# Residual sums and the output projection moved onto TensorE's own order: a two-layer hybrid decoder step

### What is the reference?

```python
xp = layer_norm(ALPHA * xp + mixer(xp) , ln_mix_g[l], ln_mix_b[l])      # mixer ends in concat(...) @ w_out
xp = layer_norm(ALPHA * xp + moe(xp, ...), ln_ffn_g[l], ln_ffn_b[l])
# moe: scores = sigmoid(x @ w_router); two experts of one group per token
#      y = gate0 * expert_a(x) + gate1 * expert_b(x)
```

### What was edited?

Mixing, on PE: the copy by POOL goes, and the products read `yT` in place. The loops over tiles are written out. In layer 0 the products of tiles 0 and 1 begin with pieces 0 to 2 and 4 to 6 once the mixer's last product is copied out of PSUM, and take pieces 3 and 7 when they are there. In layer 1 tile 0's product is laid in five parts between the steps of the ninth `body` of the sample attention. The router's weights, padded to 32 columns, become stationary in the four column groups of the array, each of which sums two of the eight pieces; ACT copies the four partial sums (`lgp`), and a product with a fold matrix adds them. On DVE, `(sx - mean) * gain` and `* rstd + bias` replace the division's shift, ACT's step, and gain and bias. SP's load of the second expert's weights waits for the last product (`m_mm`) and not for the last copy (`m_st`).

Joining: ACT makes the matrices ALPHA times identity (once) and gate times identity (two for each tile); PE multiplies them with `xres`, `y1` and `y2` and sums in PSUM (`add_up`); DVE takes moments and both LayerNorm steps from there; POOL only gathers. Gathers and residual loads of tile t+3 wait for `f_sum` of tile t.

The diff, cut:

```diff
-        wr = keep("wr", [P, KD, EXPERTS])
+        wr = keep("wr", [P, KD, QS])
...
+            lgp = yst[:, 0, 0, :]
...
+            dg = ex0[:, 0:6 * P].rearrange("p (s k c) -> p s k c", s=3, k=2)
+            alphas = ex0[:, 6 * P:7 * P]
...
-                if s == 1:
-                    sp.wait_ge(sem("m_st"), 9 * l + NT)
+            for t in range(NT):
+                store(t, t % 3)
+                if t + 3 < NT:
+                    sp.dma_start(xres[:, t % 3, :], x[rows(t + 3), :]).then_inc(sem(f"n_in_x{t % 3}"), 16)
+                if t == 7:
+                    sp.wait_ge(sem("m_mm"), 9 * l + NT)
                     load_w1(sp, l * EXPERTS + 1, 1)
...
-        def pool_mix(pool, l):
-            u = f"m{l}_"
-            with pool.Fori(0, 3) as i:
-                for s in range(3):
-                    t = i * 3 + s
-                    pool.wait_ge(sem("m_mm"), 9 * l + t + 1)
-                    nc.gpsimd.tensor_copy(yst[:, s, :, :], yT[:, :, rows(t)]).then_inc(sem("m_st"), 1)
...
+        def mix_bank(t):
+            return 2 - t % 2 * 2
+        def mix_piece(t, n, ks, first, last):
+            for k in ks:
+                ins = nc.tensor.matmul(PS[:, mix_bank(t) + n, :], yT[:, k, t * P:(t + 1) * P], wo[:, k, n * 512:(n + 1) * 512],
+                                       start=(first and k == ks[0]), stop=(last and k == ks[-1]))
+            return ins
...
+            def route_partial(t):
+                pe.wait_ge(sem("n_tpo"), 1 + 18 * l + t + 1)
+                for k in range(KD):
+                    g = k % 4
+                    ins = nc.tensor.matmul(PS[g * QS:(g + 1) * QS, 6, 0:P], wr[:, k, :], xts[:, k, :], start=(k < 4), stop=(k >= 4))
+                ins.then_inc(sem("m_rp"), 1)
...
+                pe.wait_ge(sem("m_lp"), 9 * l + t + 1)
                 pe.wait_ge(sem("m_lg"), 1 + 9 * l + t)
+                nc.tensor.matmul(PS[:, 7, 0:EXPERTS], lgp, cst[:, C_FOLD:C_FOLD + EXPERTS], start=True, stop=True).then_inc(sem("m_rm"), 1)
+            def multiply(t):
+                pe.wait_ge(sem("m_ps"), 9 * l + t + 1)
+                if l == 1 and t == NT - 1:
+                    pe.wait_ge(sem("d_yt"), 2)
+                ks = list(range(KD))
+                mix_piece(t, 0, ks[0:2], True, False)
+                if t > 1:
+                    route(t - 2)
+                mix_piece(t, 0, ks[2:], False, True)
+                mix_piece(t, 1, ks[0:4], True, False)
+                turn(t - 1)
+                mix_piece(t, 1, ks[4:], False, True).then_inc(sem("m_mm"), 1)
+                route_partial(t - 1)
+            if l == 0:
+                pe.wait_ge(sem("in_wo"), 32)
+                pe.wait_ge(sem("z_out"), 5 + 60)
+                pe.wait_ge(sem("yb_done"), 3)
+                early, late = [0, 1, 2, 4, 5, 6], [3, 7]
+                for t in range(2):
+                    for n in range(2):
+                        mix_piece(t, n, early, True, False)
+                pe.wait_ge(sem("yb_done"), 4)
+                for t in range(2):
+                    for n in range(2):
+                        ins = mix_piece(t, n, late, False, True)
+                        if t == 1 and n == 0:
+                            turn(0)
+                    ins.then_inc(sem("m_mm"), 1)
+                route_partial(0)
+            else:
+                multiply(1)
+            for t in range(2, NT):
+                multiply(t)
+            route(NT - 2)
+            turn(NT - 1)
+            route_partial(NT - 1)
+            route(NT - 1)
...
+            for t in range(NT):
+                root(act, 18 * l + t)
+                act.wait_ge(sem("n_tp"), 18 * l + t + 1)
+                part(act)
+                nc.scalar.activation(xts[:, :, :].rearrange("p (a b) c -> p a (b c)", a=2), PS[:, 4:6, :], ACT.Copy).then_inc(sem("n_tpo"), 1)
+                act.wait_ge(sem("m_rp"), 9 * l + t + 1)
+                part(act)
+                nc.scalar.activation(lgp, PS[:, 6, 0:P], ACT.Copy).then_inc(sem("m_lp"), 1)
+                act.wait_ge(sem("m_rm"), 9 * l + t + 1)
+                part(act)
+                nc.scalar.activation(logits[:, t, :], PS[:, 7, 0:EXPERTS], ACT.Copy).then_inc(sem("m_lg"), 1)
...
+                moments(dve, D, sx)
+                dve.wait_ge(sem("n_var"), 18 * l + t + 1)
+                dve.wait_ge(sem(f"n_out{s}"), 16 + 96 * l + t // 3 * 16)
+                if t >= 3:
+                    dve.wait_ge(sem("n_tp"), 18 * l + t - 3 + 1)
+                part(dve)
+                D(nc.vector.scalar_tensor_tensor(xn[:, s, :], sx[:, :], mv[:, 0:1], lng, ALU.subtract, ALU.mult))
+                dve.wait_ge(sem("n_sd"), 18 * l + t + 1)
+                D(nc.vector.reciprocal(rstd[:, :], sd[:, :]))
+                nc.vector.scalar_tensor_tensor(xn[:, s, :], xn[:, s, :], rstd[:, :], lnb, ALU.mult, ALU.add).then_inc(sem("n_ln"), 1)
...
+                if t + 3 < NT:
+                    sp.wait_ge(sem("f_sum"), 9 * l + t + 1)
+                    sp.dma_start(xres[:, t % 3, :], xm[l][(t + 3) * P:(t + 4) * P, :]).then_inc(sem(f"n_in_x{t % 3}"), 16)
                 sp.wait_ge(sem("n_ln"), 18 * l + 9 + t + 1)
...
+            for t in range(NT):
+                if t >= 3:
+                    pool.wait_ge(sem("f_sum"), 9 * l + t - 3 + 1)
...
+        def pe_ffn(pe, l):
+            def add_up(t):
+                s = t % 3
+                pe.wait_ge(sem(f"n_in_x{s}"), 96 * l + 48 + t // 3 * 16 + 16)
+                pe.wait_ge(sem("f_diag"), 9 * l + t + 1)
+                if t >= 2:
+                    pe.wait_ge(sem("f_free"), 9 * l + t - 2 + 1)
+                part(pe)
+                for n in range(2):
+                    nc.tensor.matmul(PS[:, 2 - t % 2 * 2 + n, :], alphas, xres[:, s, n * 512:(n + 1) * 512], start=True, stop=False)
+                pe.wait_ge(sem(f"f_g{s}"), 96 * l + t // 3 * 32 + 32)
+                for n in range(2):
+                    for k, y in enumerate((y1, y2)):
+                        ins = nc.tensor.matmul(PS[:, 2 - t % 2 * 2 + n, :], dg[:, s, k, :], y[:, s, n * 512:(n + 1) * 512], start=False, stop=(k == 1))
+                ins.then_inc(sem("f_sum"), 1)
...
+            for t in range(NT):
+                add_up(t)
+                if t > 0:
+                    turn(t - 1)
+            turn(NT - 1)
...
+            A(AC(alphas, ident, ACT.Copy, scale=ALPHA))
+            def diagonals(t):
+                if t >= 3:
+                    act.wait_ge(sem("f_sum"), 9 * l + t - 3 + 1)
+                A(AC(dg[:, t % 3, 0, :], ident, ACT.Copy, scale=gate[:, t, 0:1]))
+                AC(dg[:, t % 3, 1, :], ident, ACT.Copy, scale=gate[:, t, 1:2]).then_inc(sem("f_diag"), 1)
...
+            for t in range(NT):
+                s, bank = t % 3, 2 - t % 2 * 2
+                dve.wait_ge(sem("f_sum"), 9 * l + t + 1)
+                for h in range(2):
+                    D(nc.vector.bn_stats(stat[:, h, :], PS[:, bank + h, :]))
+                nc.vector.bn_aggr(mv[:, :], stat[:, :, :].rearrange("p a b -> p (a b)")).then_inc(sem("n_var"), 1)
...
+                halves = lambda x: x.rearrange("p (a b) -> p a b", a=2)
+                nc.vector.scalar_tensor_tensor(halves(xn[:, s, :]), PS[:, bank:bank + 2, :], mv[:, 0:1], halves(lng), ALU.subtract, ALU.mult
+                                               ).then_inc(sem("f_free"), 1)
+                dve.wait_ge(sem("n_sd"), n0 + t + 1)
+                D(nc.vector.reciprocal(rstd[:, :], sd[:, :]))
+                dve.wait_ge(sem("f_free"), 9 * l + t + 1)
+                nc.vector.scalar_tensor_tensor(xn[:, s, :], xn[:, s, :], rstd[:, :], lnb, ALU.mult, ALU.add).then_inc(sem("n_ln"), 1)
...
+                ks = list(range(KD))
+                if last:
+                    pe.wait_ge(sem("in_wo"), 64)
+                    pe.wait_ge(sem("o_yc"), 4)
+                    pe.wait_ge(sem("a_yt"), 2 + 32)
+                    pe.wait_ge(sem("m_ps"), 9 + 1)
+                    pe.wait_ge(sem("d_cta"), 80)
+                    pe.wait_ge(sem("d_ctd"), 80)
+                    mix_piece(0, 0, ks[0:3], True, False)
...
+                if last:
+                    mix_piece(0, 0, ks[3:6], False, False)
...
+                if last:
+                    mix_piece(0, 0, ks[6:], False, True)
+                    mix_piece(0, 1, ks[0:2], True, False)
...
+                if last:
+                    mix_piece(0, 1, ks[2:5], False, False)
...
+            mix_piece(0, 1, [5, 6, 7], False, True).then_inc(sem("m_mm"), 1)
...
-            pool_mix(pool, 0)
...
-            pool.wait_ge(sem("d_yt"), 2)
-            pool_mix(pool, 1)
```

192 lines of the change are left out of this document (39 added, 153 removed).

### What did one profiled run look like?

The page is one execution under the profiler, slowest core; times in us unless marked ns, Lnnn a source line. Parts: engine busy times, 40 slices in busy tenths (PEclk is TensorE's granted clock), DMA queues, the critical chain, the costliest instruction groups (busy, mean ns, idle before and its releaser), DMA issues. The chain is left out here.

```text
span 2523.2 us, 52781 instructions
## 1 busy us (share of the span) xinstructions
PE 2084.0 (83%) x20808; PEld 1366.3 (54%) x20809; DVE 1052.1 (42%) x1958; ACT 510.0 (20%) x918; POOL 408.0 (16%) x494
## 2 busy tenths in 40 slices
PE   5999979949999992499678999899898499899840
PEld 3666635436666672266445555666455366567530
DVE  1333323342222225469997555444233422222237
ACT  1322311100000003232224555233111000000012
POOL 0000000002222224255300000000000122122124
PEclk9999989969999996599888999899899699999975
DMA  6111241337868735511202000454413368746835
GB/s 205 43 34 34 75 160 67 134 137 266 325 257 331 298 132 175 176 42 34 80 18 100 6 6 0 164 210 160 159 67 142 134 226 328 281 169 230 339 133 191
DMA packets 148587, 382.74 MB, mean 152 GB/s; under 512 B 11592, under 2 KB 71128, under 8 KB 146472
## 3 DMA queue, kind: packets, MB, share of 16 engines
q1 hardware_dynamic: 110160, 276.55, 29.6%
q0 software_dynamic: 16480, 82.77, 9.0%
q10 hardware_dynamic: 21880, 22.55, 2.7%
HBM read 336.83 MB, written 45.00 MB: 151 GB/s over the span
## 5 line engine op out<-in xcount | busy, mean ns | idle before, releaser
L299 PE MATMUL PS<-xT,W 128*128 128x352 f32 x960 | 287.0, 462 | 28.7 <-ACTq L308 28.7
L511 PE MATMUL PS<-wo,yst 128*128 128x512 f32 x576 | 259.0, 604 | 17.0 <-POOL yst L489 15.1
L299 PEld LDWEIGHTS PS<-xT,W 128*128 128x128 f32 x960 | 183.4, 191 | 130.7 <-ACTq L308 28.3
L772 PE MATMUL PS<-xT,yst 128*32 128x256 f32 x3648 | 213.9, 386 | 29.6 <-DVE yst L843 19.2
L1024 PE MATMUL PS<-xT,W 128*128 128x352 f32 (+1 forms) x672 | 204.2, 467 | 32.7 <-ACT qT L1099 21.2
L843 DVE STREAM_TRANSPOSE yst<-yst 128x256 f32<-128x256 f32 x150 | 66.8, 445 | 361.1 <-PE PS L772 343.2
L783 PE MATMUL PS<-w,yst 128*32 128x256 f32 x3360 | 203.4, 379 | 13.0 <-DVE yst L858 12.6
L818 ACT ACTIVATE yst<-PS 128x128 f32<-128x128 f32 x150 | 41.7, 278 | 805.0 <-PE PS L772 708.9
L772 PEld LDWEIGHTS PS<-xT,yst 128*32 128x32 f32 x3648 | 142.7, 112 | 91.2 <-issue 41.4
L1024 PEld LDWEIGHTS PS<-xT,W 128*128 128x128 f32 (+1 forms) x672 | 127.4, 190 | 109.3 <-issue 45.3
L511 PEld LDWEIGHTS PS<-wo,yst 128*128 128x128 f32 x576 | 109.0, 194 | 143.3 <-issue 143.3
(11 more groups left out here) (346 smaller groups left out, 2661.9 us busy)
## 6 DMA issues: line engine op xcount, KB each, us to landing
xT<-in_w_exp_in SPq DMA_DIRECT2D x24, 2048.0 KB
w<-in_w_exp_out SPq DMA_DIRECT2D x22, 2048.0 KB
yT<-in_w_exp_in SPq DMA_DIRECT2D x20, 2048.0 KB
wo<-in_w_exp_in SPq DMA_DIRECT2D x20, 2048.0 KB
xrn<-in_w_exp_out SPq DMA_DIRECT2D x10, 2048.0 KB
yb<-yst ACTq DMA_DIRECT2D x150, 128.0 KB
W<-in_w_in_even SPq DMA_DIRECT2D x20, 512.0 KB, 3.9
xm<-xrn SPq DMA_DIRECT2D x18, 512.0 KB, 2.9
```

The costliest lines, as they stand in the source:

```text
L299: ins = nc.tensor.matmul(PS[:, n % 5, 0:CW], W5[:, p, k, :], xT[:, k, c * CW:(c + 1) * CW], start=(k == 0), stop=(k == KD - 1))
L511: ins = nc.tensor.matmul(PS[:, (t % 2) * 2 + n, :], yst[:, s, k, :], wo[:, k, n * 512:(n + 1) * 512], start=(k == 0), stop=(k == KD - 1))
L772: ins = nc.tensor.matmul(PS[q * GR:(q + 1) * GR, 0, 0:2 * P], xtb[:, k, :], w1[s][:, k, q * 2 * P:(q + 1) * 2 * P], start=(k == 0), stop=( ...
```

### What were the times without the change?

| what | us |
|---|---|
| median of three runs | 2531.3 |
| the three runs | 2525.4 to 2532.14 |
| the profiled execution: its time | 2525.24 |
| its span in the trace | 2523.2 |

### What was expected?

PE was taken to bound mixing, DVE joining. Terms -18.6 - 14.4 - 16.0 - 17.9 = -66.9 us gave 2458 for the profiled execution's 2525.24, 2464 on the median; forecast 2460, range 2446 to 2486.

### Faster or slower?

Run time went down by 3.1%.

The changed kernel takes 2449.45 us (median of four runs, 2446.73 to 2453.16) against 2529.91 of the kernel before (2525.40 to 2532.14): a ratio of 0.9685, 95% interval 0.9666 to 0.9704, some 80 us less. A second set of five runs gave 2449.07 and 0.9684 (0.9671 to 0.9697). The forecast was 2460 with a range of 2446 to 2486: right in sign, inside the range, and 10.5 us too cautious.

What follows compares the result with a forecast made beforehand.

Steps and rivals of the forecast that it cites:

- Mixing, layer 0: Mixing stage of layer 0, from its first product to the last logits: -18.6 us in all.
- The start: Layer 0 mixing up to tile 2's begin: 371.5 instead of 381.51, -10.0 us (-12.5 at full clock).
- The way from tile 2 to tile 8's product: Mixing, tile 2's begin to tile 8's end: 107.5 us instead of 113.1, -5.6 a layer.
- The end: Mixing's last tile: shorter LayerNorm chain and cheaper router at half clock, -3 us a layer.
- Mixing, layer 1: Layer 1 mixing: tile 2 begins at 1820.8 instead of 1828.3; with the later parts -16.0 us in all.
- the rival in which the early starts give nothing: Mixing, both layers: tile 0's LayerNorm, behind late residual loads, holds PE; +17, 2477 us; chance 0.05.
- That of the column groups: Mixing's router: column groups gain nothing through mode changes and weight loads; +14, 2474 us; chance 0.08.
- Joining, layer 0: Layer 0 joining: PE sets the pace at 6.04 us a tile, last norm at 1029.6 instead of 1044.03, -14.4.
- Joining, layer 1: Layer 1 joining: 5.5 us a tile between PE's and DMA's pace, ending 2496.0 against 2513.85, -17.9.
- The DMA rival: Joining, both layers: DMA sets the pace at 6.3 to 7 us a tile; 2468 to 2480 us; chance 0.12.
- The half-clock rival: Joining: PE stays at half clock, +35 and +21 us instead of -32.3; 2548 us; chance 0.05.
- experts that move: Expert stages, left alone by the diff: forecast change 0; any move would show the prediction wrong.

Runs made afterwards that it cites:

- `one_gather`: Changed kernel whose joining gathers only the first expert's row and uses it in both products; joining took 62.8 and 56.9 us.
- `no_alpha`: Changed kernel whose joining leaves out the two products with the scaled residual; 2446.39 us, joining 56.7 and 58.9 us.
- `pool_tail`: Changed kernel with one tiny GpSimd memset added behind the last tile's norm; 2453.00 us, ratio 0.9706.
- `warm_join`: Changed kernel whose joining does the second tile's residual products and four unread products before the first gathers' wait; 2450.15 us, ratio 0.9673.

### Why was the prediction right, and where it was off?

**Mixing, layer 0: right.** PE began at 334.14 (334.6 forecast), the first norm stood at 364.70 (365.0), the stall was 4.63 (4.4), the transposes behind it took 1.97 as taken from the earlier trace rows. The last logits moved by 18.6, as forecast, but that this fits to a tenth is luck, for errors cancel. The start brought 10.9 for 10.0, since the half-clock part behind the stall was shorter (tile 2 at 370.62, not 371.5). The way from tile 2 to tile 8's product brought 4.4 for 5.6, the period being 15.61 and not 15.43, because the product loses 0.19 beside the column groups, a term that the sum did not have. The end brought 3.3 for 3. The router's own 0.72 was forecast as 0.74.

**Mixing, layer 1: right in total.** -14.1 and -16.1 in two executions for -16.0. From the mixer's last copy on, mixing took 140.9 us instead of 163.0, -22.1 where the sum has -16.0 - 5.3 = -21.3; the mixer took 8.0 and 6.2 longer for the 5.3 that the ninth body was to grow by. The residual reached DVE 7.5 us behind the mixer's last copy (0.9 + 6.7 forecast), the stall was 3.43 (3.8). But the clock stayed up through that stall, the transposes took 1.09 and not 1.97; it fell in the pieces behind them (5.29 for eight instructions, 5.6 forecast).

**The early starts.** The forecast of 10.0 and 7.4 was for the whole turn. Removing them gives back only 8.8 together: the rest comes from dropping POOL's copy and the loops (5.7 in layer 0), which the sum had not set apart. So the rival in which the early starts give nothing was priced too high, at 17 for 8.8. That of the column groups was priced right, at 14.

**Joining, layer 0: right, 1.6 too cautious.** The period was 6.02 (6.04). The term that was too large is the first sum: it took 5.51 where the sum had all eight instructions at half clock (6.9).

**Joining, layer 1: right in sign, 4.2 too cautious.** Of these, 1.1 is once more the first sum (5.76 for 6.9) and 0.3 DVE's last chain (4.5 for 4.85). The other 8 x (5.5 - 5.15) = 2.8 are the step that failed, DMA's price. I divided 248 GB/s by a share of 0.74 and took 335 as the ceiling, 6.3 us a tile, and put 5.5 between that and PE's 5.19. The changed kernel moved 385 GB/s on average over 31 us. The share of busy time at a low rate was no measure of the ceiling: by the same division the trace of `one_gather` (289 GB/s at 0.84) gives 344, that of `no_alpha` in layer 0 (360 at 0.91) 396. The prediction had a better row before it, where 408 and 420 GB/s were moved at mixing's start, and read only the clock from it. The DMA rival, at 6.3 us and more in both layers, did not come; as a mechanism it stands close behind PE in layer 1.
The Trainium skill, page Perfetto Trace Analysis, section Roofline, gives about 435 GB/s for a core's 16 DMA engines when it has the memory to itself. The traces come near it, with 385 over 31 us here and 420 over 2 us in the earlier trace rows; four pieces of 0.52 MB at 435 GB/s are an estimate of 4.8 us a tile.

**The half-clock rival** did not come: the clock was 0.97 and 0.96 over joining, where it had been 0.50, and 1.00 from the end of the first sum on. As argued, sums without pauses kept the clock; `no_alpha` shows that pauses of 0.5 us at every tile do not bring it down either (layer 0), while its waits of 3.82 and 2.26 us were each followed by 0.50 (layer 1).
The page TensorE: Matmul & The Clock Gate of the Trainium skill, section on HAM oscillation, has bursts that wait for DMA start slow every time. In the changed kernel that holds for the first burst of each layer, behind 6.1 and 6.8 us of waiting (5.51 and 5.76 for eight instructions); the later ones have no wait.

**The end: missing.** 6.2 us were not in the sum. My working ended at the last norm and took the way from there to the end as fixed. It hung on POOL, whose last instruction the change moved from 2511 to 2430 us. A row for what follows the last norm would have shown it: the drain stands in the trace of before.

**The sum.** With this term and the two of joining (6.2 + 4.2 + 1.6 = 12.0), and less what layer 1's mixing (1.9) and routing and experts (4.8 + 0.4) gave back, 66.9 becomes 71.8, the difference of the traces. On the medians the difference is 80, as the execution of before that was profiled was quicker than its median; the sum itself would have been 2464 on the median, and the 2460 that was forecast had no working of its own. The prediction named experts that move as a sign that it was wrong: they took 4.5 us longer in the first trace, which the spread of 423.5 to 431.1 between executions can hold, so that this sign says nothing either way.

What is shown and what is argued: joining, its tail, the router and the early starts were each taken back or run alone. POOL's copy is read from the start of the first product, and the new LayerNorm steps in mixing and the changed wait before the load of the second expert's weights were not tried by themselves.

### What carries over to other kernels?

When a step leaves an engine, look at what else that engine did last: here POOL's closing work was the end of the program, worth a seventh of what the new joining gave in all (6.2 of 44). When one engine's load is cut, price the next two limits from work that runs near their ceiling, not by scaling a share; three kernels, without the one load, the other and both, tell the order of the limits. And after an early start, ask what the first consumer waits for: moving the first transposes behind work that was ready anyway was worth 12 us, more than the early starts themselves.

### What did the hardware show that was not expected?

- GpSimd's closing drain lasted 9.1 to 9.2 us behind a plain instruction (2513.85 to 2522.94 before; 9.198 around a memset of one column in `pool_tail`), and 11.0 behind the last gather's issue in the changed kernel (2430.68 to 2441.63). ScalarE's and VectorE's took 0.3 and 1.3 in the same trace.
- The same product instructions took 0.433 us far from column groups and 0.441 to 0.455 next to them.
- PE's clock does not follow PE's work at once. In layer 0 of the changed kernel PE worked on the first tile's residual products from 947.3 to 950.7 and then waited for rows to 956.8. The granted clock rose to 1.00 at 950.2, fell to 0.50 at 953.6 and rose again at 960.5, 3.7 us into the first sum. A wait of 2.2 us in `warm_join` was followed by 0.50 from 961.3 on, just as PE resumed. The one of 3.43 in layer 1's mixing was followed by 0.50 from 1786.5 on, 1.2 us after PE resumed, which is why the transposes there were still at full clock and the pieces behind them were not.
